# The end of the last expert, worked off in halves of 512 output columns

**Profile.** The page is one execution under the profiler, slowest core; times in us unless marked ns, Lnnn a source line. Parts: engine busy times, 40 slices in busy tenths (PEclk is TensorE's granted clock), DMA queues, the critical chain, the costliest instruction groups (busy, mean ns, idle before and its releaser), DMA issues.

```text
span 1772.0 us, 24172 instructions
## 1 busy us (share of the span) xinstructions
PE 1738.3 (98%) x8318; PEld 1444.5 (82%) x8329; DVE 1354.8 (76%) x1396; ACT 1112.6 (63%) x1270; POOL 4.6 (0%) x11
## 2 busy tenths in 40 slices
PE   8999999999999999999999999999999999999996
PEld 5898887888878988878888888888888888888885
DVE  5774565454567646679899989899899989998986
ACT  4644444444445454457777777777777777777774
POOL 0000000000000000000000000000000000000000
PEclk9999999999999999999999999999999999999999
DMA  9544555555545545849999989999899999999980
GB/s 331 179 155 159 185 179 178 190 189 187 193 142 179 166 158 175 298 165 364 368 368 362 372 315 381 378 353 367 316 378 375 360 364 372 328 369 372 356 325 37
DMA packets 207352, 486.88 MB, mean 275 GB/s; under 512 B 8588, under 2 KB 8884, under 8 KB 207284
## 3 DMA queue, kind: packets, MB, share of 16 engines
q1 hardware_dynamic: 206708, 483.94, 76.9%
q10 hardware_dynamic: 576, 2.10, 0.3%
HBM read 484.96 MB, written 1.05 MB: 274 GB/s over the span
## 4 chain that ended last, share of the span: by engine, by line
PE 97%; DVE 2%; DMA 1%; ACT 1%; issue 0%; SPq 0%; DVEq 0%
PE ps L553 29%; PE ps L554 28%; PE ps L558 28%; PE ps L624 3%; PE ps L607 1%; PE ps L616 1%; PE ps L609 1%; DMA raw<-in_w_in_dram 1%; PE ps L945 0%; PE ps L946 0%; PE ps L1003 0%; DVE w_lo L408 0%; PE ps L1004 0%; DVE wide L1419 0%; PE ps L629 0%; PE ps L802 0%
## 5 line engine op out<-in xcount | busy, mean ns | idle before, releaser
L408 DVE TENSOR_TENSOR w_lo<-raw,w_hi 128x1024 fp32r<-128x1024 f32 x580 | 678.4, 1221 | 187.5 <-ACT w_hi L401 185.7
L401 ACT ACTIVATE w_hi<-raw 128x1024 fp32r<-128x1024 f32 x580 | 579.2, 1056 | 258.9 <-PE ps L558 252.5
L408 DVE TENSOR_TENSOR w_lo<-deep,w_hi 128x1024 fp32r<-128x1024 f32 x336 | 392.2, 1222 | 44.1 <-ACT w_hi L401 43.8
L401 ACT ACTIVATE w_hi<-deep 128x1024 fp32r<-128x1024 f32 x336 | 334.7, 1055 | 77.0 <-PE ps L558 76.8
L553 PE MATMUL ps<-w_hi,ex_hi 128*128 128x512 f32 x896 | 355.3, 397 | 0.4 <-DVE ex_lo L1731 0.4
L554 PE MATMUL ps<-w_hi,ex_lo 128*128 128x512 f32 x896 | 349.2, 390 | 0.0
L558 PE MATMUL ps<-w_lo,ex_hi 128*128 128x512 f32 x896 | 276.3, 390 | 0.0
L553 PE MATMUL ps<-w_hi,xT_hi 128*128 128x512 f32 x672 | 265.2, 395 | 6.8 <-issue 4.1
L554 PE MATMUL ps<-w_hi,xT_lo 128*128 128x512 f32 x672 | 262.2, 390 | 0.0
L558 PEld LDWEIGHTS ps<-w_lo,ex_hi 128*128 128x128 f32 x896 | 168.2, 188 | 35.9
L553 PEld LDWEIGHTS ps<-w_hi,ex_hi 128*128 128x128 f32 x896 | 168.3, 188 | 35.0 <-DVE ex_lo L1731 0.6
(11 more groups left out here) (230 smaller groups left out, 1459.2 us busy)
## 6 DMA issues: line engine op xcount, KB each, us to landing
deep<-in_moe_w_gate_dram SPq DMA_DIRECT2D x64, 1024.0 KB, 6.9
raw<-in_moe_w_down_dram SPq DMA_DIRECT2D x64, 1024.0 KB, 6.5
raw<-in_w_in_dram SPq DMA_DIRECT2D x60, 1024.0 KB, 5.3
deep<-in_moe_w_up_dram SPq DMA_DIRECT2D x56, 1024.0 KB, 7.4
raw<-in_moe_w_up_dram SPq DMA_DIRECT2D x56, 1024.0 KB, 7.4
raw<-in_moe_w_gate_dram SPq DMA_DIRECT2D x48, 1024.0 KB, 7.5
deep<-in_moe_w_down_dram SPq DMA_DIRECT2D x48, 1024.0 KB, 6.5
raw<-in_dense_w_gate_dram SPq DMA_DIRECT2D x14, 1024.0 KB, 5.1
```

Of the source, the lines that this page charges most:

```text
L401: nc.scalar.activation(w_hi[:, j % SPLIT, part], unit[:, part], ACT.Copy).then_inc(hi_ready, 1)
L408: nc.vector.tensor_tensor(w_lo[:, j % SPLIT, part], source(j)[0][:, part], w_hi[:, j % SPLIT, part].bitcast(F32), ALU.subtract).then_inc(l ...
```

**Timings so far.**

- time, median of 3 runs: 1772.26 us (1771.46 to 1773.54)
- profiled execution: 1773.87 us, its span 1772.0 us
- PE (TensorE) busy: 1738.3 us, 98%
- DVE (VectorE) busy: 1354.8 us, 76%
- ACT (ScalarE) busy: 1112.6 us, 63%
- DMA, mean: 275 GB/s
- chain that ended last: PE 97%, DVE 2%, DMA 1%, ACT 1%

**Computes.**

```python
def swiglu(h, w_gate, w_up, w_down):
    return (jax.nn.silu(h @ w_gate) * (h @ w_up)) @ w_down
...
def moe_swiglu(h, w_router, w_gate, w_up, w_down):
    logits = (h @ w_router).astype(jnp.float32)
    top_v, top_i = lax.top_k(logits, TOP_K)
    top_p = jax.nn.softmax(top_v, axis=-1)
    combine = jnp.sum(jax.nn.one_hot(top_i, N_EXPERTS, dtype=jnp.float32) * top_p[..., None], axis=-2)
    combine = combine.astype(h.dtype)
    out = jnp.zeros_like(h)
    for e in range(N_EXPERTS):
        out = out + combine[..., e:e + 1] * swiglu(h, w_gate[e], w_up[e], w_down[e])
    return out
...
    for layer in range(DEPTH):
        ...
            x = x + moe_swiglu(h, moe_router[i], moe_w_gate[i], moe_w_up[i], moe_w_down[i])
    return rmsnorm(x, final_norm_w)
```

**Change tried.** The last chunk of the last expert is handled apart. Its transposes come between the two units of the down products of the chunk before, and its turned halves go into free parts of `ex_hi`. The last down products sum first columns 0 to 511, then 512 to 1023, and each half is rounded, put back, added and squared by itself; the left half's sum of squares is carried through an Identity into the bias of the root. The final norm's weights are loaded during the last expert, to free parts of `ex_lo`, in place of behind its rounding. Normalised results are written and stored in four parts of 128 x 512 in place of two of 128 x 1024. ScalarE reads the crowding flag ahead of the experts, and on ScalarE and VectorE the rounding of the last expert and all behind it now stand inside the two branches (crowded or not); before, VectorE ran its final norm behind the branch.

```diff
@@ -212,10 +212,19 @@
         ex_act = place("ex_act", [P, 512], F32)
         assert at[0] <= nc.sbuf_usable_end, at[0]
         at[0] = region
-        final_w = nc.alloc_sbuf_tensor_at("final_w", [P, D], F32, offset=region)
         ex_hi = place("ex_hi", [P, KT, 2 * P], F32R)
+        ex_lo_at = aligned()
         ex_lo = place("ex_lo", [P, KT, 2 * P], F32R)
         assert at[0] <= after_xT, at[0]
+        final_w = nc.alloc_sbuf_tensor_at("final_w", [P, KT, 2 * P], F32, offset=ex_lo_at)
+        def last_hi_of(k):
+            return ex_hi[:, k, 0:P]
+        def last_lo_of(k):
+            return ex_hi[:, 4 + k, 0:P]
...
@@ -524,9 +538,11 @@
             with sp.If(flag > 0):
                 load_experts(CROWD0)
             for t in range(2):
-                sp.wait_ge(out_ready, t + 1)
-                sp.dma_start(out[0, t * P:(t + 1) * P, :], wide[:, t, :]).then_inc(out_stored, 16)
-            sp.wait_ge(out_stored, 32)
+                for half in range(2):
+                    cols = slice(half * 512, half * 512 + 512)
+                    sp.wait_ge(out_ready, 2 * t + half + 1)
+                    sp.dma_start(out[0, t * P:(t + 1) * P, cols], wide[:, t, cols]).then_inc(out_stored, 16)
+            sp.wait_ge(out_stored, 64)
...
@@ -984,6 +1000,45 @@
                             last = transpose(ps[:, 4, k * P:k * P + P], ex_act[:, k * P:k * P + P])
                         last.then_inc(exT_ps, 1)
+                    def last_down(j, r):
+                        wait_split(pe, j, r)
+                        for half in range(2):
+                            for h in range(2):
+                                s = (j + h) % SPLIT
+                                for k in range(2):
+                                    if half == 0 and h == 1:
+                                        wait_split(pe, j + 1, r, k)
+                                    cols = slice(k * 1024 + half * 512, k * 1024 + half * 512 + 512)
+                                    two(ps[:, 2 + half, :], last_hi_of(2 * h + k), last_lo_of(2 * h + k),
+                                        w_hi[:, s, cols], start=False)
+                                    last = third(ps[:, 2 + half, :], last_hi_of(2 * h + k), w_lo[:, s, cols],
+                                                 stop=(h == 1 and k == 1))
+                                if half == 1 and h == 0:
+                                    last.then_inc(unit_used, 1)
+                            last.then_inc(unit_used if half else sums_ps, 1)
+                    def last_back():
+                        pe.wait_ge(put_back_ready, e + 2)
+                        for half in range(2):
+                            cols = slice(half * 512, half * 512 + 512)
+                            if half:
+                                pe.wait_ge(ey_hi_ready, e + 2)
+                            else:
+                                pe.wait_ge(left_hi_ready, done // NEXP + 1)
+                            for t in range(2):
+                                mm(ps[:, 4 + 2 * t + half, :], put_back[:, t * P:t * P + P], ey_hi[:, cols],
+                                   start=True, stop=False)
+                            if half:
+                                pe.wait_ge(ey_lo_ready, e + 2)
+                            else:
+                                pe.wait_ge(left_lo_ready, done // NEXP + 1)
+                            for t in range(2):
+                                last = mm(ps[:, 4 + 2 * t + half, :], put_back[:, t * P:t * P + P], ey_lo[:, cols],
+                                          start=False, stop=True)
+                                last.then_inc(back_ps if half else left_back_ps, 1)
                     def put_back_of(odd):
                         slots = slice(odd * P, odd * P + P)
@@ -1048,9 +1103,21 @@
                     pe.wait_ge(exT_lo_ready, f + (FCH + 1))
                     down(j + 4, r, False)
-                    with pe.Fori(0, FCH - 2) as i:
+                    with pe.Fori(0, FCH - 3 if last_one else FCH - 2) as i:
                         step(j + RAW, 1, f + i + (FCH + 2), r + i)
+                    if last_one:
+                        j += (FCH - 2) * RAW
+                        pe.wait_ge(ex_silu, f + (2 * FCH - 1))
+                        for h in range(2):
+                            ex_unit(j + h, 1, 4 * h, 0, r)
+                        turn(f + (2 * FCH - 1))
+                        for h in range(2):
+                            ex_unit(j + 2 + h, 1, 4 * h, 1, r)
+                        pe.wait_ge(exT_lo_ready, f + (2 * FCH - 1))
+                        deep_unit(j + 4, exT_hi, exT_lo, 0, EX_SUMS, False, False, r)
                     turn(f + 2 * FCH)
+                    if last_one:
+                        deep_unit(j + 5, exT_hi, exT_lo, 2, EX_SUMS, False, False, r)
                     if not last_one:
                         pe.wait_ge(put_in_ready, p + (done // 2 + 2))
                         gather(0)
@@ -1059,12 +1126,15 @@
                         pe.wait_ge(put_back_ready, e + 2)
                         pe.wait_ge(slot_w_ready, e + 2)
                         gather(1)
-                    down(base + PAIR_UNITS - 2, r, True)
-                    if not last_one:
+                    if last_one:
+                        last_down(base + PAIR_UNITS - 2, r)
+                        last_back()
+                    else:
+                        down(base + PAIR_UNITS - 2, r, True)
                         for h in range(2):
                             pe.wait_ge(ex_lo_ready, p * 2 + (done + 3 + h))
                             ex_unit(base + PAIR_UNITS + h, 0, 4 * h, 0, r)
-                    back_of(1)
+                        back_of(1)
                 with pe.Fori(0, NEXP // 2 - 1) as p:
...
@@ -1291,9 +1362,9 @@
                         act.wait_ge(unit_used, unit)
                         run(ex_act[:], ps[:, 0, :], ACT.Silu).then_inc(ex_silu, 1)
-                    def turn(c):
+                    def turn(c, o=exT_hi[:]):
                         act.wait_ge(exT_ps, c)
-                        run(exT_hi[:], ps[:, 4, :].rearrange("p (k t) -> p k t", k=4), ACT.Copy)\
+                        run(o, ps[:, 4, :].rearrange("p (k t) -> p k t", k=4), ACT.Copy)\
                             .then_inc(exT_hi_ready, 1)
...
@@ -1326,6 +1397,8 @@
                             step(base + RAW * s, f + i * 2 + s, r + i)
                     step(base + RAW * (FCH - 1), f + (FCH - 1), r)
                     round_out(0, r * DEEP + (base + 4 + RAW * FCH))
+                    if last_one:
+                        load_final_w()
                     step(base + RAW * FCH, f + FCH, r, between=lambda: put_back_of(1))
                     m = base + RAW * (FCH + 1)
...
@@ -1378,24 +1450,39 @@
             act.wait_ge(gap_ready, 1)
             run(prob[:, 2:4], prob[:, 0:2], ACT.Exp).then_inc(gap_exp, 1)
             split_hi(act, MOE0 + 2)
-            experts(MOE0, 0)
             act.wait_ge(routed, 1)
             flag = act.value_load(crowded[0:1, 0:1], min_val=0, max_val=1)
+            experts(MOE0, 0)
             counted = chain.n
-            def final_roots(additions):
-                load_norm_w(4)
+            def round_last(passes):
+                act.wait_ge(slot_w_ready, passes * NEXP)
+                act.wait_ge(sums_ps, passes)
+                run(ey_hi[:, 0:512], ps[:, 2, :], ACT.Copy, scale=slot_w[:, 0:1]).then_inc(left_hi_ready, 1)
+                act.wait_ge(unit_used, MOE0 + passes * NEXP * FFN_UNITS)
+                run(ey_hi[:, 512:D], ps[:, 3, :], ACT.Copy, scale=slot_w[:, 0:1]).then_inc(ey_hi_ready, 1)
+            def final_roots(passes):
                 for t in range(2):
-                    act.wait_ge(res_added, 5 + additions + t)
-                    root(t, squares_to=tok_hi)
+                    act.wait_ge(left_added, 2 * passes + t - 1)
+                    chain(run(tok_hi[:, t, 0:512], res[:, t, 0:512], ACT.Square, accum_out=stat[:, t:t + 1]))
+                    chain(run(stat[:, 12 + t:13 + t], stat[:, t:t + 1], ACT.Identity, scale=1.0 / D, bias=EPS))
+                for t in range(2):
+                    act.wait_ge(res_added, 5 + passes * 2 * NEXP + t)
+                    chain(run(tok_hi[:, t, 512:D], res[:, t, 512:D], ACT.Square, accum_out=stat[:, 10 + t:11 + t]))
+                    run(stat[:, 2 + t:3 + t], stat[:, 10 + t:11 + t], ACT.Sqrt, scale=1.0 / D,
+                        bias=stat[:, 12 + t:13 + t]).then_inc(root_ready, 1)
             with act.If(flag > 0):
+                round_last(1)
                 experts(CROWD0, NEXP)
-                final_roots(4 * NEXP)
+                round_last(2)
+                final_roots(2)
             chain.n = counted
             with act.Else():
-                final_roots(2 * NEXP)
+                round_last(1)
+                final_roots(1)
         @block.vector
@@ -1417,7 +1504,18 @@
```

(76 more changed lines are left out.)

**Predicted.** Up to its last chunk TensorE bounds the kernel (98% busy); the change acts on the serial last 23 us. Last result near 1764.9 against 1768.90, store perhaps 0.2 us shorter: about 4.1 us saved, 1768.1 us, range 1766.9 to 1770.0.

**After the run.** Change in run time: -0.27%.

The changed kernel took 1768.26 us (median of 18 runs, 1766.18 to 1769.80), the kernel before 1773.06 us in the runs beside it (1770.96 to 1774.40). The ratio is 0.9973, with a 95% interval from 0.9967 to 0.998: 4.8 us less, between 3.5 and 5.9 by the interval. The time lies in the forecast range and 0.2 us from the forecast itself. The profiled execution has a span of 1767.9 us, against 1772.0 before.

What follows compares the result with a forecast made beforehand.

Steps and rivals of the forecast that it cites:

- The turn: Last chunk's transposes: 12 products (2.7 us) fill TensorE's 1.41 us wait; minus 1.4 us, down products ending near 1754.9.
- a last rounding at 1755.05: Start of the tail count: from 1755.05, 0.6 us on ScalarE and 0.65 on VectorE, to 1756.4.
- The branch: VectorE's missing 1.5 us before its roots, read as the branch over the crowded pass; moved after the last weight split to hide.
- The halves: Left half's rounding and correction hide under the right half's 12 products; last result near 1764.9 against 1768.90.
- four half squares with their small followers: On ScalarE from 1757.1, about 0.9 us each (1.3 per whole tile before), to 1760.8.
- The stores: Last store, ending 3.1 us after the last result before: no longer for half the bytes, perhaps 0.2 us shorter.
- The strongest way to slower: Cold branch code on both engines: a 1.8 us stall four times in the tail, ending near 1775.3; slower 0.03.

**Why the prediction was right, and which of its steps were off.**

The main cause of the measured 4.8 us (1773.06 to 1768.26; 4.38 us in the profiled tails) is two waits taken off a serial tail, and not the halves of 512 columns, which give the change its name. One is TensorE's wait behind the last transposes, 1.6 us; the other is VectorE's at its branch over the unused second pass, 1.5 us, with the final norm's weights loaded early so that their transfer did not take its place. With everything but the halves in place, and TensorE's granted clock at 1.00 in the last put-back, the tail was 3.10 us shorter than before; the halves, with the smaller stores that go with them, brought 1.28 us more. The figures of parts below are from profiled tails, one execution of each kernel, counted from the start of VectorE's last multiplication into `ex_act` (the last activation), which stands before everything that was changed.

- **The turn (the last chunk's transposes and their rounding): forecast 1.4 us, measured 1.65.** The prediction said that a unit of products put behind the last transposes would fill TensorE's idle time there. With the turn alone moved, the last rounding started 10.23 us after the activation in place of 11.90. The mechanism was right; the size was taken from the idle time in the row (1.41 us), which is counted from the modelled end of the transposes. From their start to the next product it was 2.01 us before (1748.82 to 1750.83) and 0.36 us after (1746.39 to 1746.75), and that difference is the 1.65 us. The forecast also counted on from a last rounding at 1755.05, where its 1.4 us off the start before (1756.61) gives 1755.2; this slip leaned by luck towards what was measured (10.23 us after the activation is 1754.94 on the clock of the kernel before).
- **The branch: forecast 1.5 us, right in sum, incomplete in its reason.** The prediction read VectorE's late start on the roots in the kernel before (1764.49, the first root being there at 1762.96) as the branch over the second, crowded pass. With VectorE's branch moved and nothing else, it started 0.04 us after the first root, so that reading is shown. But that kernel's last result came only 0.86 us earlier: the first final product then waited 0.62 us for the final weights, which had been issued behind the branch of ScalarE and took 4.6 us to land. The prediction's sum named no such wait. None came because the change also loads the weights during the last expert; branches and early weights together gave 1.5 us, by subtraction (3.10 less 1.61 for the turn there). The kernel made to measure these two without the new turn does not give it directly: TensorE's granted clock fell to 0.50 in its last put-back. But from the start of the work on the roots to the last result it took 4.40 us, against 4.99 with VectorE's branch moved alone, so the wait for the weights was gone. What VectorE's branch waits for is open. The stall was 1.82 us in the kernel before and 2.08 us with the turn alone moved, and in both the trace has one packet of the instruction queue near its start (between 1762.50 and 1762.75, and between 1760.25 and 1760.50), without the engine that it was for. The Trainium skill, in "Runtime: NRT & Kernel Launch", section "Instruction fetch mechanics", says that a taken branch to a target outside the fetched pages has to fetch that page first. The stalls and these packets agree with that in kind; no run here separates the fetch from the rest.
- **The halves: the overlap was there, but worth less than the sum had it.** The forecast set the last result 4.0 us earlier (1764.9 against 1768.90), which leaves 1.1 us for the halves beside the turn's 1.4 and the branch's 1.5; 0.65 was measured, against whole tiles with the granted clock at 1.00 in the put-back. The additions ended 2.27 us earlier than with whole tiles (14.09 against 16.36). But four half squares with their small followers took 0.98 us each on ScalarE (forecast 0.9), so the work on the roots began only 1.29 us earlier; and VectorE's last stretch grew from 4.42 to 5.06 us, by one more small operation per tile and by halves that took 1.41 us a pair against 1.28 us whole (forecast 1.3). The forecast put the last result at 1764.9; it was 1765.44, of which 0.28 us stood upstream of the change already (the activation at 1744.99 against 1744.71).
- **The stores: forecast 0.2 us, measured 0.64.** The last store of 256 KB landed 2.1 us after its issue, one of 512 KB 2.6 us. With whole stores in the otherwise unchanged new kernel the last result stayed in place and the span ended 0.64 us later. The Trainium skill, in "DMA: Bandwidth & Descriptors", section "Anatomy of one DMA — SWDGE (gpsimd) path", gives a transfer on the software queue a fixed part of about 2.0 us and a part that grows with its bytes. By its fit, an estimate, 256 KB less would be 0.6 us less. These stores are issued by SyncE: the traces show 0.5 us less at landing, near that, but both their times are below what the fit gives (3.2 and 2.6 us), and for them the measured times decide.
- **The strongest way to slower did not occur.** It was that the instructions moved inside the branches would start with a stall of the old branch's length, 1.8 us, four times over in the serial tail. In the changed kernel ScalarE rounded the left half 0.09 us after its sums (1752.47 to 1752.56), and VectorE's correction followed ScalarE directly: both branches ended in time under TensorE's products. VectorE's two later starts came within 0.04 us of what released them (1755.91 to 1755.95, and 1760.35 to 1760.38).

So the forecast of 1768.1 us met 1768.26 with two errors that cancelled, the last result 0.3 us too optimistic once the upstream shift is taken off, and the store 0.4 us too pessimistic. Against the kernel before in the same set of runs the saving was 4.8 us, where 4.1 was forecast; the kernel before read 1773.06 there and 1772.26 in the three runs known ahead, so that the time itself was met to 0.2 us is partly chance. The interval of the measured saving (3.5 to 5.9 us) holds the 4.1, and the profiled 4.38 too.

**What to carry to other kernels.**

In a serial tail, list for each late start not only what released it but also what would have released it next: hiding a branch of 1.5 us gave 0.9 us until the weights behind it were loaded early. Flags should be read and branches taken while another engine still has work queued, and loads with no dependence on the result should not be issued behind a branch. Splitting a tail in halves pays on steps that run under another engine's work; on the last engine it costs (here 0.64 us of VectorE's time against 1.29 us gained ahead of it), though a smaller last store gives some back.

**What the runs showed of the hardware.**

- TensorE's granted clock could fall to 0.50, its lower level of 1.2 GHz, inside the last put-back, after some 2.6 us with no product. It did so in two profiled executions (whole tiles with the branches moved, with either turn), and not in three others that paused 2.5 us (before; VectorE's branch alone moved; the turn alone). A put-back product then took 0.63 us in place of 0.40, and the additions ended 0.9 to 1.3 us later. With ten products on zeros in the pause the granted clock was 1.00. With the halves TensorE's pauses there were under 1 us, and the clock did not fall. Whether the fall belongs to those two kernels or to those executions, and whether the ten products prevented it, stays open.
- The stall at one and the same branch of VectorE was 1.82 us in the kernel before and 2.08 us with the turn moved.
- The transfer of the final norm's weights took 4.3 to 4.7 us in the empty tail and 11.7 to 12.4 us when issued among the expert weights, which did not matter there since it had over 100 us.
